# Head norms by sums of squares in two fp32r terms, with two of the sums a chunk later

**Profile.** One profiled execution on the slowest core, in us unless ns is written; L12 is line 12 of the kernel. 1 busy time (PEld: TensorE's weight loads), 2 busy tenths in 40 slices (PEclk: granted clock), 3 DMA queues, 4 the chain that ended last, 5 costly groups with the idle time before them and its releaser, 6 DMA issues.

```text
span 2187.9 us, 31310 instructions
## 1 busy us (share of the span) xinstructions
PE 2133.3 (98%) x11749; PEld 1806.7 (83%) x11749; DVE 1328.4 (61%) x1326; ACT 974.1 (45%) x1134; POOL 46.5 (2%) x71
## 2 busy tenths in 40 slices
PE   5988989999999999999999999999999999999999
PEld 3856858888888888888989899888888888888887
DVE  3668977555655655566777567656554555554563
ACT  4344435343444444443643457744433434443442
POOL 0000000000000000001000000000000000000000
PEclk9999989999999999999999999999999999999999
DMA  9899996667767666766665454666656656656654
GB/s 387 326 378 355 390 376 215 211 220 207 216 211 220 202 220 212 213 210 212 201 182 155 142 149 144 203 188 186 192 192 187 188 192 191 183 192 191 185 190 153
DMA packets 219357, 479.52 MB, mean 219 GB/s; under 512 B 14748, under 2 KB 15128, under 8 KB 218504
## 3 DMA queue, kind: packets, MB, share of 16 engines
q1 hardware_dynamic: 211940, 450.98, 63.9%
q0 software_dynamic: 6656, 26.21, 3.8%
q10 hardware_dynamic: 676, 1.14, 0.1%
HBM read 473.02 MB, written 5.25 MB: 219 GB/s over the span
## 4 chain that ended last, share of the span: by engine, by line
PE 90%; DVE 4%; DMA 3%; ACT 1%; issue 1%; SPq 0%; DVEq 0%; ACTq 0%
PE ps L451 22%; PE ps L471 14%; PE ps L473 13%; PE ps L472 13%; PE ps L452 11%; PE ps L455 3%; PE ps L457 3%; PE ps L456 3%; DMA raw<-in_w_mod_dram 2%; PE ps L519 1%; DVE acc L1389 1%; PE ps L827 1%; DVE wl L1364 1%; DMA raw<-in_w_mem_kv_dram 1%; PE ps L561 1%
## 5 line engine op out<-in xcount | busy, mean ns | idle before, releaser
L1364 DVE TENSOR_TENSOR wl<-raw,wh 128x1024 fp32r<-128x1024 f32 x688 | 813.0, 1222 | 341.9 <-ACT wh L971 340.4
L971 ACT ACTIVATE wh<-raw 128x1024 fp32r<-128x1024 f32 x688 | 701.3, 1054 | 548.2 <-DMA raw<-in_w_down_dram 161.2
L451 PE MATMUL ps<-xt,wh 128*128 128x512 f32 x2048 | 726.6, 399 | 2.6 <-issue 2.6
L452 PE MATMUL ps<-xt,wl 128*128 128x256 f32 x2048 | 576.6, 282 | 0.0
L451 PEld LDWEIGHTS ps<-xt,wh 128*128 128x128 f32 x2048 | 386.5, 189 | 100.2 <-issue 5.2
L471 PE MATMUL ps<-wh,u 128*128 128x512 f32 x1120 | 436.7, 390 | 0.3 <-DVE wl L1364 0.3
L472 PE MATMUL ps<-wl,u 128*128 128x512 f32 x1120 | 435.8, 389 | 0.0
L473 PE MATMUL ps<-wh,u 128*128 128x512 f32 x1120 | 435.8, 389 | 0.0
L452 PEld LDWEIGHTS ps<-xt,wl 128*128 128x128 f32 x2048 | 388.9, 190 | 0.3
L471 PEld LDWEIGHTS ps<-wh,u 128*128 128x128 f32 x1120 | 210.2, 188 | 45.1 <-DVE wl L1364 0.6
L473 PEld LDWEIGHTS ps<-wh,u 128*128 128x128 f32 x1120 | 210.2, 188 | 43.8
(11 more groups left out here) (286 smaller groups left out, 1554.9 us busy)
## 6 DMA issues: line engine op xcount, KB each, us to landing
raw<-in_w_mod_dram SPq DMA_DIRECT2D x160, 512.0 KB, 8.5
raw<-in_w_mlp_in_dram SPq DMA_DIRECT2D x128, 512.0 KB, 3.8
raw<-in_w_mlp_out_dram SPq DMA_DIRECT2D x128, 512.0 KB, 4.0
raw<-in_w_up_dram SPq DMA_DIRECT2D x128, 512.0 KB, 3.8
raw<-in_w_down_dram SPq DMA_DIRECT2D x128, 512.0 KB, 3.7
raw<-in_w_in_dram SPq DMA_DIRECT2D x96, 512.0 KB, 3.8
raw<-in_fnet_w_out_dram SPq DMA_DIRECT2D x32, 512.0 KB, 5.6
slot<-in_w_mod_dram POOLq DMA_DIRECT2D x32, 512.0 KB, 4.8
```

Source lines behind the costliest of these rows:

```text
L451: mm(o, a, flat(xt[:, kt, :, :]), start=first, stop=end, skip_group_check=True)
L452: last = mm(o[:, 0:S], b, xt[:, kt, 0, :], start=False, stop=end, skip_group_check=True)
L971: A(flat(wh[:, i, :, :]), raw[:, landed[0], :], ACT.Copy).then_inc(sem("w_hi"), 1)
L1364: V.tensor_tensor(flat(wl[:, s, :, :]), raw[:, s, :], flat(wh[:, i, :, :]).bitcast(F32), ALU.subtract).then_inc(sem("w_lo"), 1)
```

**Old kernel.**

- median of 3 runs: 2192.26 us (2187.39 to 2192.86)
- the profiled execution: 2189.92 us, span 2187.9 us
- PE busy: 2133.3 us, 98% of the span
- DVE busy: 1328.4 us, 61%
- ACT busy: 974.1 us, 45%
- chain that ended last: PE 90%, DVE 4%, DMA 3%, ACT 1%
- mean granted clock of TensorE: 0.991

**Reference program.**

```python
def rms_norm_2(x, g):
    xf = x.astype(jnp.float32)
    y = xf * lax.rsqrt(jnp.mean(xf * xf, axis=-1, keepdims=True) + EPS)
    return (y * g.astype(jnp.float32)).astype(x.dtype)
...
        xn = rms_norm_2(h, attn_norm_g)
        proj = xn @ w_in
        (gq, gk, gv, gg, ga, fq, fk, fv, fg, ff, mq, mg) = jnp.split(proj, _split_points(), axis=-1)
...
        gla_o = gla_chunked(_heads(gq, GLA_HEADS), _heads(gk, GLA_HEADS),
                            _heads(gv, GLA_HEADS), _heads(log_a, GLA_HEADS))
...
        fq_h = rms_norm_2(_heads(fq, FOX_HEADS), fox_q_norm_g)
        fk_h = rms_norm_2(_heads(fk, FOX_HEADS), fox_k_norm_g)
...
        fox_o = forgetting_attention(fq_h, fk_h, _heads(fv, FOX_HEADS), log_f)
...
        mq_h = rms_norm_2(mq.reshape(B, S, MEM_HEADS, HEAD_DIM), mem_q_norm_g)
        m_logits = jnp.einsum('bshd,bmhd->bhsm', mq_h, mk).astype(jnp.float32) * HEAD_DIM ** -0.5
        m_p = jax.nn.softmax(m_logits, axis=-1)
        mem_o = jnp.einsum('bhsm,bmhd->bshd', m_p.astype(mv.dtype), mv)

        o = jnp.concatenate([gla_o, fox_o, mem_o], axis=2)
        o = rms_norm_2(o, out_norm_g.reshape(N_OUT_HEADS, HEAD_DIM)).reshape(B, S, -1)
        gate = jnp.concatenate([jax.nn.silu(gg), jax.nn.sigmoid(fg), jax.nn.sigmoid(mg)], axis=-1)
        h = h + (o * gate) @ w_out
```

**Modification.** For five of the six sums (all but that of `mo`) the squares are copied as fp32r by ScalarE (`square_hi`), VectorE subtracts the copy for a low term (`square_lo`), and TensorE adds high and low in two fp32r matmuls for each bank (`att_sums_split`). The sum of "o" moves from (7, 3) to (7, 4), that of "fo" from (9, 7) to (10, 0). The squares of `fq` and `fk` move from behind ScalarE's pass of group 6 into that of group 7.

```diff
--- before.py
+++ after.py
@@ -136,6 +136,11 @@
         pf = at("pf", [P, 8, S], F32, AU + 16 * KB)
         fosq = at("fosq", [P, 4, S], F32, AU + 16 * KB)
         pm = at("pm", [P, 8, S], F32, AU + 24 * KB)
+        osq_hi, fqsq_hi, fksq_hi, mqsq_hi, fosq_hi = (at(n, [P, k, S], F32R, AU + o * KB) for n, k, o in (
+            ("osq_hi", 8, 16), ("fqsq_hi", 4, 24), ("fksq_hi", 4, 28), ("mqsq_hi", 4, 8), ("fosq_hi", 4, 20)))
+        osq_lo, fqsq_lo, fksq_lo, fosq_lo = (at(n, [P, k, S], F32R, AU + o * KB) for n, k, o in (
+            ("osq_lo", 8, 0), ("fqsq_lo", 4, 8), ("fksq_lo", 4, 12), ("fosq_lo", 4, 16)))
+        mqsq_lo = at("mqsq_lo", [P, 4, S], F32R, O_TMP)
         fq, fk, fv, mq = (at(n, [P, 4, S], F32, O_H + i * 4 * KB) for i, n in enumerate(("fq", "fk", "fv", "mq")))
         pt = at("pt", [P, 4, 2, S], F32, O_H)
         ot = at("ot", [P, KT, S], F32, O_Y)
@@ -153,6 +158,7 @@
 
         ident = const("ident", [P, P], F32)
         ones = const("ones", [P, P], F32)
+        ones_r = const("ones_r", [P, P], F32R)
         vrow = const("vrow", [P, P], F32)
         vt = const("vt", [P, VROWS], F32)
         lmask = const("lmask", [P, 8, P], U8, 1)
@@ -842,9 +848,17 @@
 
             def att_sums(name, n, sq, tiles, bank):
 
-                pe.wait_ge(sem(name + "_sq"), n)
+                pe.wait_ge(sem("head_sq"), HEAD_SQUARES.index(name) + n)
                 for j in range(tiles // 2):
                     last = mm(ps[:, bank + j, :], ones[:, :], flat(sq[:, 2 * j:2 * j + 2, :]), start=True, stop=True)
+                last.then_inc(sem(name + "_mm"), 1)
+
+            def att_sums_split(name, sq_hi, sq_lo, tiles, bank):
+
+                pe.wait_ge(sem("square_lo"), SPLIT_SUMS.index(name) + 1)
+                for j in range(tiles // 2):
+                    mm(ps[:, bank + j, :], ones_r[:, :], flat(sq_hi[:, 2 * j:2 * j + 2, :]), start=True, stop=False)
+                    last = mm(ps[:, bank + j, :], ones_r[:, :], flat(sq_lo[:, 2 * j:2 * j + 2, :]), start=False, stop=True)
                 last.then_inc(sem(name + "_mm"), 1)
 
             def att_qk(name, qq, kk):
@@ -898,21 +912,22 @@
                         att_level(2 * (k - 2) + 1)
                     if (k, i) == (6, 6):
                         att_gla_out()
-                    if (k, i) == (7, 3):
-                        att_sums("o", 1, osq, 8, 4)
+                    if (k, i) == (7, 4):
+                        pe.wait_ge(sem("ws_hi"), 2)
+                        att_sums_split("o", osq_hi, osq_lo, 8, 4)
                     if (k, i) == (7, 7):
                         pe.wait_ge(sem("o_ln"), 1)
-                        att_sums("fq", 1, fqsq, 4, 4)
-                        att_sums("fk", 1, fksq, 4, 6)
+                        att_sums_split("fq", fqsq_hi, fqsq_lo, 4, 4)
+                        att_sums_split("fk", fksq_hi, fksq_lo, 4, 6)
                     if (k, i) == (8, 3):
                         att_qk("fox", fq, fk)
                     if (k, i) == (9, 1):
                         att_turn("fox", pf)
                     if (k, i) == (9, 4):
                         att_pv("fox", lambda sb_, hd: fvv[:, sb_, hd * P:(hd + 1) * P])
-                        att_sums("mq", 1, tmp, 4, 6)
-                    if (k, i) == (9, 7):
-                        att_sums("fo", 1, fosq, 4, 4)
+                        att_sums_split("mq", mqsq_hi, mqsq_lo, 4, 6)
+                    if (k, i) == (10, 0):
+                        att_sums_split("fo", fosq_hi, fosq_lo, 4, 4)
                     if (k, i) == (10, 3):
                         pe.wait_ge(sem("mkv_in"), 32)
                         pe.wait_ge(sem("fo_ln"), 1)
@@ -1238,6 +1253,7 @@
             hi_static(CH * G_WIN + 7)
             act.wait_ge(sem("narrow_in"), 48)
             A(wsh[:, :, :], wsr[:, :, :], ACT.Copy).then_inc(sem("ws_hi"), 1)
+            A(ones_r[:, :], ones[:, :], ACT.Copy).then_inc(sem("ws_hi"), 1)
 
 
             def lvl_exp(n):
@@ -1246,7 +1262,27 @@
 
             def square(name, dst, src, ready, value=1):
                 act.wait_ge(sem(ready), value)
-                A(dst, src, ACT.Square).then_inc(sem(name + "_sq"), 1)
+                A(dst, src, ACT.Square).then_inc(sem("head_sq"), 1)
+
+            def square_hi(name, dst, src):
+                act.wait_ge(sem("head_sq"), HEAD_SQUARES.index(name) + 1)
+                A(dst, src, ACT.Copy).then_inc(sem("square_hi"), 1)
+
+            def key_squares(j):
+
+                if j == 1:
+                    square("fq", fqsq[:, :, :], fq[:, :, :], "evacuated", G_WIN + 5)
+                    square_hi("fq", fqsq_hi[:, :, :], fqsq[:, :, :])
+                if j == 2:
+                    square("fk", fksq[:, :, :], fk[:, :, :], "evacuated", G_WIN + 6)
+                    act.wait_ge(sem("fc_out"), 16)
+                    square_hi("fk", fksq_hi[:, :, :], fksq[:, :, :])
+
+            def mq_square_hi(j):
+
+                if j == 3:
+                    act.wait_ge(sem("fox_qk_ready"), 1)
+                    square_hi("mq", mqsq_hi[:, :, :], tmp[:, :, :])
 
             def head_roots(*norms):
 
@@ -1307,7 +1343,8 @@
                     for i in range(4):
                         hi_static(CH * (G + 1) + i)
                 else:
-                    hi_run(CH * G + 4, gate_steps(k - 1) if k >= 9 else forget_logs if k == 1 else None)
+                    hi_run(CH * G + 4, gate_steps(k - 1) if k >= 9
+                           else {1: forget_logs, 7: key_squares, 8: mq_square_hi}.get(k))
 
                 if 2 <= k <= 5:
                     lvl_exp(2 * (k - 2) + 1)
@@ -1318,6 +1355,7 @@
                 if k == 9:
                     head_roots(("mq", tmp, 6, 2))
                     square("fo", fosq[:, :, :], ot[:, 8:12, :], "fo_out")
+                    square_hi("fo", fosq_hi[:, :, :], fosq[:, :, :])
                 if k == 10:
                     soft_exp("mem", pm)
                 if k == 11:
@@ -1329,8 +1367,7 @@
                     lvl_exp(2 * (k - 1))
                 if k == 6:
                     square("o", osq[:, :, :], ot[:, 0:8, :], "gla_out")
-                    square("fq", fqsq[:, :, :], fq[:, :, :], "evacuated", G_WIN + 5)
-                    square("fk", fksq[:, :, :], fk[:, :, :], "evacuated", G_WIN + 6)
+                    square_hi("o", osq_hi[:, :, :], osq[:, :, :])
                 if k == 7:
                     square("mq", tmp[:, :, :], mq[:, :, :], "evacuated", G_WIN + 8)
                     head_roots(("fq", fqsq, 4, 2), ("fk", fksq, 6, 2))
@@ -1923,13 +1960,33 @@
                     V.tensor_tensor_scan(fc[32:36, P:S], ones[32:36, :], fft[32:36, P:S], fc[32:36, P - 1:P],
                                          ALU.mult, ALU.add).then_inc(sem("fc_ready"), 1)
 
+            def square_lo(name, dst, sq, sq_hi):
+
+                dve.wait_ge(sem("square_hi"), SPLIT_SUMS.index(name) + 1)
+                V.tensor_tensor(dst[:, :, :], sq[:, :, :], sq_hi[:, :, :].bitcast(F32), ALU.subtract).then_inc(sem("square_lo"), 1)
+
+            def squares_lo(j):
+
+                if j == 1:
+                    square_lo("o", osq_lo, osq, osq_hi)
+                if j == 4:
+                    square_lo("fq", fqsq_lo, fqsq, fqsq_hi)
+                if j == 5:
+                    square_lo("fk", fksq_lo, fksq, fksq_hi)
+
+            def mq_square_lo(j):
+
+                if j == 7:
+                    square_lo("mq", mqsq_lo, tmp, mqsq_hi)
+
             for k, (name, off) in enumerate(WIN_GROUPS):
                 G = G_WIN + k
                 if k == 0:
                     for i in range(4):
                         lo_static(CH * (G + 1) + i)
                 else:
-                    lo_run(CH * G + 4, gate_steps(k - 1) if k >= 9 else forget_sums if k == 1 else None)
+                    lo_run(CH * G + 4, gate_steps(k - 1) if k >= 9
+                           else {1: forget_sums, 7: squares_lo, 8: mq_square_lo}.get(k))
 
                 if k == 0:
                     dve.wait_ge(sem("la_mm"), 1)
@@ -1955,6 +2012,7 @@
                     V.tensor_copy(banks(ot[:, 8:12, :]), ps[:, 4:6, :]).then_inc(sem("fo_out"), 1)
                     dve.wait_ge(sem("mq_root"), 1)
                     scale_heads(mq, lambda j: v("mqg"), tmp[:, :, :], 4).then_inc(sem("mem_qk_ready"), 1)
+                    square_lo("fo", fosq_lo, fosq, fosq_hi)
                     dve.wait_ge(sem("mem_qk_ready"), 1)
                 if k == 10:
                     soft("mem", pm, False)
@@ -2022,6 +2080,8 @@
 WIN_GROUPS = [("gq", 0), ("gk", 0), ("gv", 0), ("gv", GC), ("fq", 0), ("fk", 0), ("fv", 0), ("mq", 0),
               ("gg", 0), ("gg", GC), ("fg", 0), ("mg", 0)]
 RAW_TURN = (6, 2, 4, 6)
+HEAD_SQUARES = ("o", "fq", "fk", "mq", "fo", "mo")
+SPLIT_SUMS = ("o", "fq", "fk", "mq", "fo")
 N_ROWS = 13
 N_CONSTS = 3
 G1_ROWS_AT = {0: 8, 1: 12, 3: 16, 5: 24, 6: 28}
```

**After the run.** About level: a run takes 0.26% more time than it did.

The changed kernel took 2197.22 us (median of 14 runs, 2193.23 to 2201.22) against 2192.03 us of the kernel before on the same chip (14 runs, 2187.39 to 2193.42): a ratio of 1.0026, 95% interval 1.0018 to 1.0033, so 5.2 us more (3.9 to 7.2 by the interval).

A forecast was written before the change was run, and what follows sets the result against it. TensorE sets the pace, but between 1264 and 1300 us the chain runs through VectorE and ScalarE. Second softmax 4.9 us later against 0.7 us of slack loses 4.2: 2192.3 + 4.2 gives 2196.5 us, range 2189 to 2201.

The forecast's parts named there:

- TensorE saves 4.9 us, and what lies ahead of fox's softmax is lost: TensorE's sums: 24 records cheaper, 4.9 us; the 3.2 us saved ahead of fox's weights turn into waiting, 1.6 us saved behind.
- The root of "o" (the output of the first attention) comes 2.9 us later: Group 7: added ScalarE work stands ahead of o's root, 2.9 us later; VectorE evacuates mq 2.4 us later.
- The subtraction for mq adds 1.15 us: VectorE, ahead of fox's softmax: 1.15 us more, so fox's weights come 3.6 us later and TensorE inherits all of it.
- The sum of fo (fox's output) a chunk later: Behind fox's softmax: sum 2.9 us later, ScalarE's next splits and second softmax 4.9 us later, 0.7 us slack, 4.2 lost.
- The way to a clear slowdown: Behind the attention: late gates also hold up the output projection, some 4 us more, 2200.5 us; slower overall given 0.16.

**Why the prediction was right.**

The prediction was 2196 us (range 2189 to 2201), some 4 us or 0.2% more, likeliest within 0.3%. Measured were 2197.22 us, 5.2 us more than the kernel before on the same chip, ratio 1.0026 (1.0018 to 1.0033). The mechanism held and its size was low by some 2 us in the trace (6.2 us against the 4.2 that were added up); that the median came within 1.2 us of 2196 is partly luck, since single runs of the changed kernel scatter over 8 us.

**The main cause.** The change takes 4.9 us off TensorE and puts copies and subtractions on ScalarE and VectorE, ahead of two softmaxes for which TensorE waits: that of fox, the forgetting attention, and behind it that of the memory's attention. The place of that work in the two engines' order is the main cause. TensorE's waits in the attention (from the evacuation of `fv` to the first one of the output projection) grew from 1.2 to 8.6 us, and the attention from 168.5 to 174.7 us. With the copies and subtractions left out and TensorE's matmuls kept, the kernel took 2192.5 us, no longer different from before (1.0005, 0.9993 to 1.0017), and the attention 170.9 us: 3.8 of the 6.2 us were gone (the rest is 1.1 us by which the root of fox's output still came later and 1.3 us behind the second softmax, where the clock fell). With only VectorE's scaling of the output `o` moved behind the evacuation of `mq`, and all the work kept, the attention took 4.2 us less than in the changed kernel. The two overlap and do not add up: both bring fox's softmax weights back to where they came before.

**TensorE saves 4.9 us, and what lies ahead of fox's softmax is lost.** Held. A bank of 512 columns went from 2 x 0.43 to 2 x 0.227 us; the prediction's own 24 x (0.43 - 0.23) is 4.8, not 4.9, which changes nothing. With the f32 sums put back fox's softmax weights came at the same time to 0.01 us; behind them the 1.6 us of the two later sums counted (the attention took 3.3 us more, and the other half fell behind the second softmax, where the granted clock was 0.51). A rule of thumb points the other way. The Trainium skill, "Perfetto Trace Analysis", section "Identifying the Most-Contended Engine", says to optimize the engine with the highest occupancy first, and for TensorE to look at the weight loads rather than at the matmuls' busy time. By either, that engine is TensorE here (matmuls 98% of the span, weight loads 83%, VectorE 61%), and a saving on it that showed whole would have given some 2187 us. The trace disagrees for this stretch, where TensorE's waits grew by 7.4 us.

**The root of "o" (the output of the first attention) comes 2.9 us later, so `mq` is evacuated 2.4 us later.** Held: ScalarE ended the root 25.7 us after the evacuation of `fv` instead of 22.8, and `mq` followed 2.5 us later than before.

**The subtraction for mq adds 1.15 us, so fox's weights come 3.6 us later.** Held: 3.65 us. Not foreseen in words was that TensorE's longest wait (3.5 us) would stand ahead of fox's logits, one step earlier on the same chain; as VectorE sets the time of the softmax, that cost nothing further (with matmuls put into this wait the weights came no earlier).

**The sum of fo (fox's output) a chunk later makes the second softmax 4.9 us later, 4.2 us in all.** Here the size was off: the root made from this sum came 6.6 us later and the attention took 6.2 us longer in the traces. The largest term that was missing is the clock. Behind waits of 3.5 and 2.1 us the granted clock fell to 0.55 and 0.57, the lower of its two levels for most of the slice, and fox's transposes took 3.25 instead of 1.97 us. With matmuls of identity by identity in those waits the clock stayed at 1.00, that root came 1.08 us earlier and the attention took 1.1 us less. The Trainium skill, "TensorE: Matmul & The Clock Gate", section "What's actually happening", describes a gate that sets the array's clock by how busy it has recently been; the trace agrees. Some 0.6 us of the root's delay stay unexplained. And moving the sum back did not save the chunk's 2.9 us: put behind its old chunk, TensorE waited 1.9 us for the low term instead, and the attention took only 0.45 us less.

**The way to a clear slowdown, late gates that hold up the output projection.** It did not come: from the copy of the last attention's output to the first evacuation of the projection it took 26.7 us, against 27.1 before. Of the 6.6 us by which the second softmax came later 6.2 came through (some 0.3 us of slack, where the prediction had 0.7), and nothing was added behind it.

**What to carry to other kernels.**

Work moved from the busiest engine to idle ones is not free if it stands, in their order, ahead of something the busy engine waits for; look for the step on the chain that now comes behind it, and move that one first (here one scaling, 4.2 us). It was not made free here: with that scaling, a subtraction and the sum of fo all moved, the attention still took 2.7 us more than before the change. A saving ahead of a point where the busy engine already waits only makes that wait longer (here 3.2 of the 4.9 us). When counting a new wait on TensorE, add what its clock may lose behind it (here 0.8 to 1.6 us on the 16 transposes, where it fell).

**What the runs showed of the hardware.**

The length of wait behind which TensorE's granted clock fell was not the same in the kernel before, the changed one and its six variants. It fell behind waits of 3.5 us (twice), 3.0, 2.8 (twice), 2.1 and 1.9 us. Behind waits of 2.3 us it fell in two kernels and stayed in three, among them the changed one; behind 1.7 us it stayed twice. Where it fell, the 16 transposes behind it took 2.8 to 3.6 us instead of 2.0, and fox's logits 5.4 and 6.7 us instead of 3.6.

From the first step of the root of fox's output (fo) to the weights of the second softmax, a chain of steps of ScalarE and VectorE took 32.26 us, the same to 0.03 us in all eight kernels. TensorE's logits for that softmax lie in between, but were done 8 us before VectorE copied them in the kernel before and 6 us or more ahead in the others. So a delay on such a chain can be read from a single trace, where a whole run scatters by several us.
